# First projection units over scaled x, with the shift added later as one number per column

## The chip, the cores and the metric

The kernel runs on the 8 cores of one Trainium2 chip, as eight copies of one program. Each core owns 64 of the 512 tokens and computes them from its own causal window of the sequence; nothing is exchanged between cores. Every core reads the whole weights from HBM. The metric is device time in microseconds of the slowest core, as the median of several executions.

## The reference, cut to what matters

The whole is one layer of an encoder block: a mixer of two head groups (softmax attention with a forget gate, and a gated delta rule), then a channel mixer. The change touches only the start, where the modulation is made and applied:

```python
cond = jax.nn.silu(c)
mod = cond @ w_ada + b_ada                       # 2048 -> 6 * 2048
sh_m, sc_m, ga_m, sh_f, sc_f, ga_f = split(mod, 6)
h = rms_norm(x, norm_mix_pre) * (1 + sc_m) + sh_m
proj = h @ w_in                                  # all q, k, v, gates of both head groups
...                                              # conv of width 4, SiLU, attention, delta rule, w_out
x = x + ga_m * rms_norm(y, norm_mix_post)
...                                              # the same again around w_up, conv, w_down
```

`w_ada` has 2048 rows and 12288 columns (100 MB in f32). Its first 2048 columns give the shift of the mixer, the next 2048 its scale. All is f32; matrix products with weights are done as three products of a high and a low part (`hi*hi + hi*lo + lo*hi`), both in the format fp32r.

## The kernel before, in words

**Layout.** Activations stand with the features on the partitions: `xnT` is 16 blocks (k = 0 to 15) of 128 features by 512 tokens, and `x_hi`, `x_lo` are its two parts. Weights are loaded in pieces of 1 MB. A weight piece of 128x2048 is split in two parts of 128x1024: ScalarE (ACT) copies the high part (`hi(part)`, L1075), VectorE (DVE) subtracts it for the low part (`lo(part)`, L1540), and TensorE (PE) uses both.

**The first phase** (here: up to the first conv, L1682) makes h and, with it, the first six column groups of the projection: four k heads and two v heads of the delta rule, 6 MB of `w_in` (`("w", 0)` to `("w", 5)`, cut in 12 parts), and the gate logits (`fab`, 24 columns, in bank G0). Since a column group sums over all 16 feature blocks, PE works block by block: the four k heads and two v heads keep six banks open. A block k can be used as soon as its h is there.

h needs shift and scale of its features, and these are 4096 columns of `w_ada`, 32 MB. They come in four quarters. Quarter q takes the 512 shift columns and the 512 scale columns of the features 512q to 512q+511 (`ADA_GROUPS`), in 8 loads of 1 MB (each of them two DMAs of 512 KB). DVE multiplies each 128x1024 slice by one number per partition and adds it up (`ada`, L1578 and L1580: 16 instructions in a quarter). Then PE sums over the partitions (L639, 8 columns), DVE adds `b_ada` and makes the scale (L1555, L1605, L1606), and for each of four blocks ACT scales `xnT` (L1109), DVE adds the shift (L1599, with `mask_b` so that padded tokens stay zero), ACT copies the high part `x_hi` (L1118) and GpSimd (POOL) subtracts it for `x_lo` (L1477).

**Orders.** All DMAs of `w_ada` and `w_in` are issued by SyncE (SP) in one order, `MIX_LOADS`, into 11 slots of 1 MB (`MIX_SLOT`); before a slot is written again SP waits for the step that read it last, and everything behind waits with it. DVE's order in the first phase is `A_ORDER`. ACT's and PE's are written out. The x tile (4 MB) is loaded by ACT's own queue; small vectors, masks and rows that are broadcast to all partitions by POOL's queue. At the start ACT takes the squares of x, one `Ln` and `Exp` for the root, multiplies x (L1093), and PE transposes (L572) with ACT evacuating (L1097).

**After the first phase** DVE runs the convs of the six heads (`conv`, L1682 and L1686, four instructions each), ACT their SiLU and squares, PE the next units of the projection (`feature_unit`, L591 to L595, `token_unit`, L610 to L614), each of which waits for its `lo`. At 273.4 us the first of eight steps of the delta rule begins, woven with more projection and with the remaining 68 MB of `w_ada`. From about 900 us on it is the channel mixer, over 140 MB of weights.

## Time and profile before

| what | us |
|---|---|
| median of 3 runs | 1353.28 (1349.17 to 1353.54) |
| the profiled execution, its own time | 1355.32 |
| its span on the slowest core (core 3) | 1353.3 |
| span of the 8 cores | 1340.3 to 1353.3 |
| first `ada` on DVE | 36.9 |
| first conv on DVE | 205.9 |
| first step of the delta rule on DVE | 273.4 |

The table of stretches is the way in: it cuts the span at these three points and says how busy each engine and the DMA engines were between them. All times of the trace are of core 3, counted from the start of its span.

### The profile page before, as it was taken

To read this page: it belongs to the slowest core of one execution; us is meant where nothing else is said; L and a number is where in the kernel's file an instruction comes from. 1 tells how busy PE (TensorE), PEld (TensorE's weight loads), DVE (VectorE), ACT (ScalarE), POOL (GpSimd) and SP (SyncE) were. 2 spreads that over 40 slices of the span, in tenths; PEclk is the share of its full clock that TensorE was granted. 3 is DMA by queue.
4 is the path that set the end of the run, shared out by engine and by line. 5 is a ranking of instruction groups with operands and counts; after the bars stand their busy time and mean duration, and the time that the engine had idled before them with its cause. 6 is when DMAs were issued, how large, how long until landed. Compare 5 with 4: busy or idle time off the path is not lost. (4 is left out here: it accounts for less than half of the span.)

```text
span 1353.3 us, 14621 instructions; the slowest of 8 cores (1340.3 to 1353.3 us)
## 1 busy us (share of the span) xinstructions
PE 1126.4 (83%) x5438; PEld 835.1 (62%) x5438; DVE 1041.5 (77%) x1323; ACT 681.7 (50%) x864; POOL 228.4 (17%) x154
## 2 busy tenths in 40 slices
PE   0476669798989898899888977997998989797976
PEld 0365557677867777787776765655555555554553
DVE  0578868867886866767847767587899999989896
ACT  2622226646445363422223113586776777676766
POOL 2011110021312213134211000000121222222210
PEclk9876779899999999999989888997998999999988
DMA  9898952736565554657567986899999999999991
GB/s 219 265 273 273 297 155 76 201 114 215 166 203 148 187 186 142 203 148 205 175 197 248 285 270 206 255 311 325 321 336 327 331 324 329 335 334 327 324 357 69
DMA packets 149254, 326.82 MB, mean 241 GB/s; under 512 B 6098, under 2 KB 61570, under 8 KB 142974
## 3 DMA queue, kind: packets, MB, share of 16 engines
q1 hardware_dynamic: 146560, 316.06, 72.9%
q0 software_dynamic: 2016, 5.60, 2.6%
q10 hardware_dynamic: 608, 4.23, 0.9%
q8 instruction: 43, 0.70, 0.2%
q14 instruction: 27, 0.22, 0.1%
HBM read 325.31 MB, written 0.56 MB: 241 GB/s over the span
## 5 line engine op out<-in xcount | busy, mean ns | idle before, releaser
L1075 ACT ACTIVATE w_hi<-raw 128x1024 fp32r<-128x1024 f32 x164 | 169.2, 1053 | 151.9 <-DMA raw<-w_in 125.7
L1540 DVE TENSOR_TENSOR w_lo<-raw,w_hi 128x1024 fp32r<-128x1024 f32 x160 | 205.7, 1300 | 40.7 <-ACT w_hi L1075 39.9
L1540 DVE TENSOR_TENSOR w_lo<-raw_ffn,w_hi 128x1024 fp32r<-128x1024 f32 x159 | 213.2, 1365 | 16.7 <-ACT w_hi L1075 15.7
L1075 ACT ACTIVATE w_hi<-raw_ffn 128x1024 fp32r<-128x1024 f32 x176 | 183.9, 1057 | 68.3 <-PE acc L1033 26.7
L591 PE MATMUL acc<-x_hi,w_hi 128*128 128x512 f32 x416 | 173.9, 418 | 10.3 <-DVE w_lo L1540 9.9
L593 PE MATMUL acc<-x_lo,w_hi 128*128 128x512 f32 x416 | 173.1, 416 | 0.0
L595 PE MATMUL acc<-x_hi,w_lo 128*128 128x512 f32 x416 | 170.7, 410 | 0.0
L1580 DVE SCALAR_TENSOR_TENSOR ada_one<-raw,cond,ada_one 128x1024 f32<-128x1024 f32 x97 | 130.1, 1342 | 25.4 <-DMA raw<-w_ada 22.6
L1049 PE MATMUL G<-w_hi,hid 128*128 128x512 f32 x176 | 81.3, 462 | 26.7 <-DVE w_lo L1540 23.0
L1500 POOL TENSOR_TENSOR work<-work,cst 128x512 f32<-128x512 f32 x48 | 74.2, 1553 | 165.3 <-PE G L621 108.4
L591 PEld LDWEIGHTS acc<-x_hi,w_hi 128*128 128x128 f32 x416 | 81.9, 197 | 29.1 <-issue 13.4
L595 PEld LDWEIGHTS acc<-x_hi,w_lo 128*128 128x128 f32 x416 | 81.5, 196 | 15.1
L593 PEld LDWEIGHTS acc<-x_lo,w_hi 128*128 128x128 f32 x416 | 81.9, 197 | 14.2 <-issue 0.5
L1528 POOL TENSOR_TENSOR w_lo<-raw_ffn,w_hi 128x1024 fp32r<-128x1024 f32 x17 | 43.4, 2555 | 241.3 <-ACT w_hi L1075 241.3
L1031 PE MATMUL acc<-w_hi,h_hi 128*66 128x512 f32 x176 | 71.6, 407 | 11.4 <-DVE w_lo L1540 8.7
L1050 PE MATMUL G<-w_lo,hid 128*128 128x512 f32 x176 | 76.1, 433 | 0.0
L1225 ACT ACTIVATE work<-G 128x512 f32<-128x512 f32 x40 | 23.8, 595 | 99.9 <-PE G L572 99.9
L621 PE MATMUL G<-work 128*128 128x128 f32 x432 | 58.0, 277 | 15.9 <-POOL work L1508 12.1
L1032 PE MATMUL acc<-w_lo,h_hi 128*66 128x512 f32 x176 | 70.5, 401 | 0.0
L1843 DVE TENSOR_TENSOR work<-work,G 128x256 f32<-128x256 f32 x40 | 16.8, 419 | 69.8 <-PE G L829 69.7
L1033 PE MATMUL acc<-w_hi,h_lo 128*66 128x512 f32 x176 | 70.3, 399 | 0.0
L1049 PEld LDWEIGHTS G<-w_hi,hid 128*128 128x128 f32 x176 | 36.5, 207 | 54.0 <-DVE w_lo L1540 39.3
(372 smaller groups left out, 2337.5 us busy)
## 6 DMA issues: line engine op xcount, KB each, us to landing
raw<-w_ada SPq DMA_DIRECT2D x62, 1024.0 KB, 6.1
raw_ffn<-w_up SPq DMA_DIRECT2D x52, 1024.0 KB, 22.0
raw<-w_in SPq DMA_DIRECT2D x49, 1024.0 KB, 6.9
raw_ffn<-w_down SPq DMA_DIRECT2D x26, 1024.0 KB, 24.1
raw<-w_up SPq DMA_DIRECT2D x20, 1024.0 KB, 21.8
kv<-w_ada SPq DMA_DIRECT2D x32, 512.0 KB, 11.0
raw<-w_ada SPq DMA_DIRECT2D x24, 512.0 KB, 11.2
raw_ffn<-w_out SPq DMA_DIRECT2D x10, 1024.0 KB, 17.6
```

Of the source, the lines that this page charges most:

```text
L591: mm(acc[u % 2][:, :], hi[:, c], xs(x_hi, k), start=k == 0, stop=False)
L593: mm(acc[u % 2][:, :], hi[:, c], xs(x_lo, k), start=False, stop=False)
L595: last = mm(acc[u % 2][:, :], lo[:, c], xs(x_hi, k), start=False, stop=k == KB - 1)
L1031: mm(dst, xt(h2_hi, k), hi, start=k == 0, stop=False)
L1032: mm(dst, xt(h2_hi, k), lo, start=False, stop=False)
L1033: last = mm(dst, xt(h2_lo, k), hi, start=False, stop=k == KB - 1)
L1049: mm(G[q][:, :], lhs, part_at(w_hi, part)[:, c], start=p == 0 and kk == 0, stop=False)
L1050: last = mm(G[q][:, :], lhs, part_at(w_lo, part)[:, c], start=False, stop=p == NB - 1 and kk == 4 * n - 1)
L1075: A(part_at(w_hi, part), src_of(part), ACT.Copy).then_inc(S["hi_ready"], 1)
L1500: TT(heads(Upb[l % 2]), heads(Up_t), over_heads(cs(C_MU + P * (l + 1))), ALU.mult).then_inc(S["upb_ready"], 1)
L1540: TT(part_at(w_lo, part), src_of(part), part_at(w_hi, part).bitcast(F32), ALU.subtract)\
L1580: ins = STT(total, src, cond[:, k:k + 1], total, ALU.mult, ALU.add)
```

## The change

- **Split in two.** The quarters hold only scale columns: `ADA_GROUPS` now begins with four groups of 512 columns (4 loads each, one DMA per load, cut in four slices of 128x512), and then two groups of 1024 shift columns (8 loads each, two slices of 128x1024).
- **Scaled x first.** ACT scales `xnT` and copies `x_hi` at once (`scaled`), POOL makes `x_lo`, and the first units and the gate logits accumulate over scaled x without the shift.
- **The shift as a number per column.** Since (xs + mask * shift) @ W = xs @ W + mask * (shift @ W), DVE needs shift @ W for the six column groups: the same six pieces of `w_in` are loaded a second time (`("b", 0)` to `("b", 5)`, 6 MB) and multiplied and added up like `w_ada` (`bias`), for the gate columns by `gate_bias`. PE sums over the partitions (`bias_sums`, ahead of the last part), DVE takes the seven numbers (`take_bias`), and `add_bias` adds them to a bank ahead of its conv.
- **Back to h.** Later units need h, so `turn_to_h(k)` adds the two parts up, adds the shift, and ACT and POOL split anew: 16 more `x_hi` and 16 more `x_lo`. The blocks 12 to 15 come after the second conv.
- **Start.** x is loaded first, on SP's queue; the constants come in two DMAs, the five broadcasts of small vectors later. The root is taken block by block, x is no longer multiplied: PE multiplies by a diagonal matrix of 1/root in place of transposing, and ACT and DVE each evacuate half.

DVE's order at the end of the first phase, up to the first conv, before: the last loads of quarter 3, the scale, and the four blocks.

```order
L1580 SCALAR_TENSOR_TENSOR gate<-raw,cond,gate 128x1024 x4
L1580 SCALAR_TENSOR_TENSOR gate<-kv,cond,gate 128x1024 x2
L1555 TENSOR_TENSOR mod<-nb,vec 128x2x4
L1605 TENSOR_SCALAR s_mix<-mod 128x4
L1606 TENSOR_TENSOR s_mix<-s_mix,vec 128x4
L1599 SCALAR_TENSOR_TENSOR xnT<-work,mod,xnT 128x512
L1540 TENSOR_TENSOR w_lo<-kv,w_hi 128x1024
L1599 SCALAR_TENSOR_TENSOR xnT<-work,mod,xnT 128x512 x2
L1540 TENSOR_TENSOR w_lo<-kv,w_hi 128x1024
L1599 SCALAR_TENSOR_TENSOR xnT<-work,mod,xnT 128x512
L1540 TENSOR_TENSOR w_lo<-raw,w_hi 128x1024
```

The same place in the changed kernel, from the taking of the second shift group to the first addition of a bias (L1692 is `bias`, L1675 and L1676 `turn_to_h`, L1606 `lo`, L1712 `add_bias`).

```order
L1617 TENSOR_TENSOR mod<-nb,vec 128x8
L1692 SCALAR_TENSOR_TENSOR ada_two<-kv,mod,ada_two 128x512 x8
L1675 TENSOR_TENSOR xnT<-x_hi,x_lo 128x512
L1676 SCALAR_TENSOR_TENSOR xnT<-work,mod,xnT 128x512
...
L1606 TENSOR_TENSOR w_lo<-kv,w_hi 128x1024
L1692 SCALAR_TENSOR_TENSOR ada_two<-raw,mod,ada_two 128x256 x8
L1692 SCALAR_TENSOR_TENSOR ada_two<-raw,mod,ada_two 128x512 x4
L1700 TENSOR_TENSOR qn<-fab_raw,mod 128x384
L1701 TENSOR_REDUCE sq<-qn 128x24
L1606 TENSOR_TENSOR w_lo<-kv,w_hi 128x1024
L1707 COPY st<-nb 128x7
L1712 SCALAR_TENSOR_TENSOR acc<-work,st,acc 128x512
```

Scale and first use of the blocks have left this place; the bias sums, a second pass over the blocks and an addition ahead of the conv stand there now.

SP's order at the end of the first phase in the changed kernel (the second loads of `w_in`; "waits lo_ready" in the second row is for the low part that reads the slot last, `lo(11)`).

```order
L557 DMA kv<-w_in 128x4x512 [waits ada_step]
L557 DMA raw<-w_in 128x8x256 [waits lo_ready]
L557 DMA kv<-w_in 128x4x512 [waits ada_step] x2
L557 DMA raw<-w_in 128x8x256 [waits ada_step]
L557 DMA raw<-w_in 128x4x512 [waits ada_step]
L557 DMA kv<-w_in 128x16x128 [waits lo_ready]
```

Five of the six second loads, and the next unit's weights, now stand behind a wait for DVE's `lo(11)`.

ACT's order at the start of the first phase, before and then after: in the changed kernel all four scalings and splits of a quarter stand together (L1161, L1164), and the high part of the next weight (L1125) behind them.

```order
L1075 ACTIVATE w_hi<-raw 128x1024 x2
L1109 ACTIVATE xnT<-xnT,s_mix 128x512 x3
L1118 ACTIVATE x_hi<-xnT 128x512
L1109 ACTIVATE xnT<-xnT,s_mix 128x512
L1118 ACTIVATE x_hi<-xnT 128x512 x3
```

```order
L1125 ACTIVATE w_hi<-raw 128x1024
L1161 ACTIVATE xnT<-xnT,s_mix 128x512 x4
L1164 ACTIVATE x_hi<-xnT 128x512 x4
L1125 ACTIVATE w_hi<-raw 128x1024 x2
```

Before, two high parts were ready ahead of a quarter; now one is, and the second comes eight instructions later.

The diff, cut to its core:

```diff
-ADA_GROUPS = [(q, 4 + q) for q in range(4)] + [(sl, sl + 1) for sl in range(8, 24, 2)]
-N_FIRST = 4
+ADA_GROUPS = [(4 + q,) for q in range(4)] + [(0, 1), (2, 3)] + [(sl, sl + 1) for sl in range(8, 24, 2)]
+N_FIRST = 6
+A_TEXT = """ada:0-3 mods:0 lo:0-2 ada:4-7 mods:1 lo:3-4 ada:8-11 mods:2 lo:5 ada:12-15 mods:3 lo:6
+    ada:16-18 lo:7 ada:19-22 lo:8 ada:23-25 lo:9 take:4 turn:0-3 ada:26-27 lo:10 ada:28-29 turn:4-7 ada:30-31
+    lo:11 b:0-1 take:5 b:2-3 turn:8-11 lo:12 b:4-5 fabb:0 lo:13 bsum:0"""
...
+MIX_LOADS = [("ada", n) for n in range(4)] + [("w", 0), ("w", 1)]
+MIX_LOADS += [("ada", n) for n in range(4, 8)] + [("w", 2)]
+MIX_LOADS += [("ada", n) for n in range(8, 12)] + [("w", 3), ("w", 4)]
+MIX_LOADS += [("ada", n) for n in range(12, 16)] + [("w", 5)]
+MIX_LOADS += [("ada", n) for n in range(16, 32)] + [("b", n) for n in range(6)]
...
+A_SUMS = {(1, 1): 8, (3, 0): 12, (4, 0): 16, (6, 0): 24, (8, 1): 32}
+A_BIAS = (11, 0)
...
+            for b in range(4):
+                sp.dma_start(x_tok[b], xw[b * P:(b + 1) * P, :]).then_inc(S[f"x_in{b}"], 16)
...
@@ PE: feature_unit, first_part
+                        if u == 0:
+                            pe.wait_ge(S["h_ready"], KB + k + 1)
...
+                    ada_sums(A_SUMS.get((part, i), 0))
+                    if (part, i) == A_BIAS:
+                        bias_sums()
...
@@ ACT
+            hi(0)
+            scaled(0)
+            for p in range(1, 5):
                 hi(p)
+            scaled(1)
+            hi(5)
+            scaled(2)
+            scaled(3)
+            for p in range(6, 10):
+                hi(p)
+            shifted(0, 4)
+            hi(10)
+            shifted(4, 8)
+            hi(11)
+            shifted(8, 12)
+            hi(12)
+            hi(13)
+            act.wait_ge(S["fab_biased"], 1)
...
                 if h == 0:
+                    shifted(12, 16)
                     hi(14)
...
@@ POOL
-            for k in range(KB):
-                pool.wait_ge(S["h_hi_done"], k + 1)
+            for k2 in range(2 * KB):
+                k = k2 % KB
+                pool.wait_ge(S["h_hi_done"], k2 + 1)
                 TT(xs(x_lo, k), xs(xnT, k), xs(x_hi, k).bitcast(F32), ALU.subtract).then_inc(S["h_ready"], 1)
...
@@ DVE
+            def turn_to_h(k):
+
+                v.wait_ge(S["w_used"], 3 * (k // 4 + 1))
+                ch(TT(xs(xnT, k), xs(x_hi, k).bitcast(F32), xs(x_lo, k).bitcast(F32), ALU.add))
+                STT(xs(xnT, k), mask_b, mod[:, k:k + 1], xs(xnT, k), ALU.mult, ALU.add).then_inc(S["h_shifted"], 1)
...
+                if at < 6:
+                    ch(add_bias(src[:, :], at))
...
-            lo(12)
             run(conv("k", 0), CONV)
-            lo(13)
+            v.wait_ge(S["fab_done"], 1)
+            add_bias(G[0][0:NFAB, :], 6, NFAB).then_inc(S["fab_biased"], 1)
             run(conv("k", 1), CONV)
+            for k in range(12, 16):
+                turn_to_h(k)
             lo(14)
```

## Rows read from the trace of the kernel before

**Rows 1.** Stretches of the span: busy time (count) of each engine, clock, DMA share, GB/s.

```profile
0.00:36.90 36.90, 1.78 (x6) 1.11 (x6) 1.07 (x4) 12.60 (x15) 8.17 (x19) 1.00 0.92 229
36.90:205.90 169.00, 110.30 (x441) 90.91 (x442) 123.47 (x109) 53.02 (x69) 25.89 (x19) 0.77 0.81 247
205.90:273.40 67.50, 58.41 (x245) 45.67 (x244) 60.09 (x105) 42.24 (x56) 0.79 (x1) 0.95 0.54 155
273.40:900.00 626.60, 560.82 (x3102) 455.71 (x3101) 444.43 (x525) 248.28 (x367) 115.97 (x85) 0.95 0.65 200
900.00:1353.00 453.00, 395.11 (x1648) 241.75 (x1646) 412.48 (x585) 325.54 (x360) 77.59 (x30) 0.94 0.94 311
```

**Rows 2.** Waits in 36.9 to 205.9: who waited for what, total us, times, longest.

```profile
DVE mod L1555 <- PE nb L639: 14.3, 4, 3.7
DVE kv L1682 <- PE G L703: 8.2, 1, 8.2
```

**Rows 3.** The start: instructions in order, start, duration, idle before and its cause.

```profile
19.34 1.33 PE L670 MATMUL G<-cst,work 128*128 128x128 f32 x5 [2.30 <-DMA work<-norm_ffn_post]
36.88 0.75 DVE L1578 TENSOR_SCALAR ada_one<-raw,cond 128x1024 f32<-128x1024 f32 x1 [19.51 <-DMA raw<-w_ada]
38.82 3.77 PE L572 MATMUL G<-cst,kv 128*128 128x128 f32 x16 [18.15 <-ACT kv L1093]
```

**Rows 4.** Groups of DVE instructions in 36.9 to 205.9, by form: busy us, mean ns.

```profile
L1580 DVE SCALAR_TENSOR_TENSOR gate<-kv,cond,gate 128x1024 f32<-128x1024 f32 x20 | 27.5, 1374 | 2.4 <-DMA kv<-w_ada 1.6
L1599 DVE SCALAR_TENSOR_TENSOR xnT<-work,mod,xnT 128x512 f32<-128x512 f32 x16 | 20.2, 1265 | 3.2 <-ACT xnT L1109 3.2
L1580 DVE SCALAR_TENSOR_TENSOR ada_one<-kv,cond,ada_one 128x1024 f32<-128x1024 f32 x11 | 16.1, 1468 | 0.6
L1580 DVE SCALAR_TENSOR_TENSOR gate<-raw,cond,gate 128x1024 f32<-128x1024 f32 x10 | 15.1, 1507 | 4.2 <-DMA raw<-w_ada 3.7
L1580 DVE SCALAR_TENSOR_TENSOR ada_one<-raw,cond,ada_one 128x1024 f32<-128x1024 f32 x11 | 14.1, 1284 | 5.4 <-DMA raw<-w_ada 5.0
L1580 DVE SCALAR_TENSOR_TENSOR ada_one<-raw_early,cond,ada_one 128x1024 f32<-128x1024 f32 x8 | 10.3, 1285 | 5.3 <-DMA raw_early<-w_ada 3.5 <-issue 1.7
L1540 DVE TENSOR_TENSOR w_lo<-kv,w_hi 128x1024 fp32r<-128x1024 f32 x5 | 6.1, 1216 | 0.0
```

**Rows 5.** DVE and POOL in order of time: start, duration; the blocks of quarter 0, two later.

```profile
75.13 1.80 DVE L1599 SCALAR_TENSOR_TENSOR xnT<-work,mod,xnT 128x512 f32<-128x512 f32 x1
77.63 2.40 DVE L1580 SCALAR_TENSOR_TENSOR gate<-raw,cond,gate 128x1024 f32<-128x1024 f32 x1
79.95 0.74 DVE L1599 SCALAR_TENSOR_TENSOR xnT<-work,mod,xnT 128x512 f32<-128x512 f32 x1
134.27 10.74 DVE L1580 SCALAR_TENSOR_TENSOR ada_one<-kv,cond,ada_one 128x1024 f32<-128x1024 f32 x8
...
294.96 0.41 DVE L1843 TENSOR_TENSOR work<-work,G 128x256 f32<-128x256 f32 x1
75.12 1.26 POOL L1477 TENSOR_TENSOR x_lo<-xnT,x_hi 128x512 fp32r<-128x512 f32 x1 [33.85 <-ACT x_hi L1118]
77.67 1.27 POOL L1477 TENSOR_TENSOR x_lo<-xnT,x_hi 128x512 fp32r<-128x512 f32 x1 [1.29 <-ACT x_hi L1118]
```

**Rows 6.** A group of DVE's in 205.9 to 273.4, by form, as in Rows 4.

```profile
L1692 DVE TENSOR_TENSOR kv<-kv,sq 128x512 f32<-128x512 f32 x1 | 0.7, 680 | 0.0
```

**Rows 7.** ACT in order of time in the first quarter's blocks.

```profile
68.40 2.00 ACT L1075 ACTIVATE w_hi<-raw 128x1024 fp32r<-128x1024 f32 x2 [6.72 <-DMA raw<-w_in]
72.57 1.95 ACT L1109 ACTIVATE xnT<-xnT,s_mix 128x512 f32<-128x512 f32 x3 [2.17 <-DVE s_mix L1606]
74.43 0.61 ACT L1118 ACTIVATE x_hi<-xnT 128x512 fp32r<-128x512 f32 x1
```

**Rows 8.** DMA between 36.9 and 205.9, by queue, and the landing of w_ada.

```profile
q1 hardware_dynamic: 25419, 41.40, 79.4%
...
kv<-w_ada SPq DMA_DIRECT2D x32, 512.0 KB, 11.0
```

More of the change, by code:

```diff
@@ L191, in ada_full, with ada_blocks, ada_steps_to @@
 def ada_full(n):
-    return n // 8
+    return n // 4 if n < 16 else 4 + (n - 16) // 8
+def ada_blocks(n):
+    return range(4 * (n % 4), 4 * (n % 4) + 4) if n < 16 else range(2 * (n % 8), 2 * (n % 8) + 2)
+def ada_steps_to(n):
+    return sum(len(ada_blocks(m)) for m in range(n + 1))
 class Chain:
@@ L388, in mix_dmas @@
         def mix_dmas(slot, end):
-            dmas = [2 if m < ("ada", N_ADA0) and m[0] == "ada" else 1 for m in MIX_LOADS]
-            return sum(dmas[a] for a in range(end) if MIX_SLOT[a] == slot)
+            return MIX_SLOT[:end].count(slot)
         def mix_landed(at):
@@ L407, in landed, with bias_blocks, bias_steps_to @@
             return ring_in[slot], 16 * (earlier + RING_SLOT[:wn - W_RING + 1].count(slot))
+        def bias_blocks(n):
+            row = n // 3 * 8
+            if n % 3 == 1:
+                return range(row, row + 8)
+            return range(row + n % 3 // 2 * 4, row + n % 3 // 2 * 4 + 4)
+        def bias_steps_to(n):
+            return sum(len(bias_blocks(m)) for m in range(n + 1))
         def src_of(part):
@@ L664, in turn_x @@
                     if idx >= 2:
-                        pe.wait_ge(S["xn_ready"], idx - 1)
-                    turn(G[2 + idx % 2], x_tok[b][:, k4 * 512:(k4 + 1) * 512]).then_inc(S["xt_done"], 1)
+                        pe.wait_ge(S["xn_dve" if idx % 2 else "xn_act"], idx // 2)
+                    for h in range(GRP):
+                        last = mm(G[2 + idx % 2][:, h * P:(h + 1) * P], x_tok[b][:, (4 * k4 + h) * P:(4 * k4 + h + 1) * P],
+                                  x_diag[b], start=True, stop=True)
+                    last.then_inc(S["xt_done"], 1)
             pe.wait_ge(S["rows_in2"], 9 * 16)
@@ L1570, in ada @@
                             if k == 0:
-                                before = [m for m in range(g) if ada_acc[m] is ada_acc[g]]
+                                before = [m for m in range(g) if ada_room[m] & ada_room[g]]
                                 if before:
@@ new lines, in _, with bias @@
+            bias_steps = 0
+            def bias(n):
+                nonlocal bias_steps
+                v.wait_ge(*mix_landed(MIX_AT["b", n]))
+                total, ks = (bias_v, bias_blocks(n)) if n % 3 == 1 else (bias_k, bias_blocks(n))
+                width = 2048 // len(ks)
+                for i, k in enumerate(ks):
+                    src = mix_place(MIX_AT["b", n])[:, i * width:(i + 1) * width]
+                    if k == 0:
+                        ins = TS(total, src, mod[:, k:k + 1], None, ALU.mult)
+                    else:
+                        v.wait_ge(S["bias_step"], bias_steps)
+                        ins = STT(total, src, mod[:, k:k + 1], total, ALU.mult, ALU.add)
+                    ins.then_inc(S["bias_step"], 1)
+                    bias_steps += 1
@@ L1601, in mix_scale, with add_bias @@
+            def add_bias(bank, n, rows=P):
+                v.wait_ge(S["bias_taken"], 1)
+                return STT(bank, mask_b[0:rows], st[0:rows, 16 + n:17 + n], bank, ALU.mult, ALU.add)
             def mix_scale(first, end):
@@ L1624, in _ @@
                     mix_scale(4 * n, 4 * n + 4)
-                elif kind == "shift":
-                    shift(n)
+                elif kind == "take":
+                    ada_take(n + 1)
+                    v.wait_ge(S["ada_taken"], taken)
+                elif kind == "turn":
+                    turn_to_h(n)
+                elif kind == "b":
+                    bias(n)
+                elif kind == "fabb":
+                    gate_bias()
+                elif kind == "bsum":
+                    take_bias()
                 else:
```

201 lines of the change are left out of this document (108 added, 93 removed).

## The prediction

> **What bounds the kernel now.** I read the stretches first [rows 1]. From 900 us on the DMA engines are 94% busy at 311 GB/s: that part follows the weights and starts when the mixer ends. From 273.4 to 900 us PE is busy 560.8 of 626.6 us. The change leaves both alone, so a delay or a gain at 273.4 us should reach the end whole. What the change can move lies in the first two stretches. In 36.9 to 205.9 us no engine is full: PE 110 of 169 us, DVE 123.5, DMA 0.81. So I read the waits there [rows 2]. DVE stands idle 45.5 us (169.0 - 123.5): 14.3 for PE's sums over the partitions (4 times 3.6), 8.2 at the end for PE's last products, the rest in pieces for DMAs and ACT. The chain is a loop: 8 loads, DVE, PE sum, ACT, DVE, ACT, POOL, PE, four times. In 205.9 to 273.4 us DVE is busy 60.1 of 67.5 us: it is the bound there, with PE (58.4) close.
>
> The change breaks the loop, since PE gets its blocks after 16 MB of `w_ada` in place of 32. What then is late next? I make a ledger of DVE, the fullest engine next to the DMA, from its first `ada` to the first conv.
>
> **Start: no gain for DVE.** Before, it begins at 36.9 us, when the first load has landed behind x [rows 3]. Now it first evacuates half of the turned x. PE cannot turn before the small vectors are in: its five transposes of them start at 19.3 us [rows 3], on DMAs of a queue that does not move; with less traffic beside them I say 16 to 18. Four blocks of x follow, 16 products each in 3.8 us [rows 3], with ACT's squares and roots between them: I say 4 x 4.4 us. So DVE's first `ada` is at 35.5 us (31 to 38). Its loads are no limit: x, small ones and the first four loads are 9 MB, in by 39 us at 229 GB/s [rows 1], and DVE wants the fourth at 45.
>
> **DVE's work up to the first conv.**
> - 64 slices of 128x512 of `w_ada` in place of wide ones: 0.745 us each, as the undisturbed 128x512 of the same form [rows 5], 47.7 us.
> - 32 slices of 128x1024: 1.285 us [rows 4], 40.0 us (two are plain products of 0.74). Before, all were wide: 64 slices, 80 us. Narrow ones add 8 us for nothing, 32 fixed parts of some 0.2 us.
> - 14 low parts at 1.216 us [rows 4]: 17.0 (before 13).
> - 12 blocks turned to h: 0.68 + 0.745 us [rows 6, 5], 17.1. Before, 16 shifts of 0.745, 11.9 us.
> - The bias, new: four loads of 4 x 0.745, two of 8 x 0.42 (a 128x256, [rows 5]), 18.6 us.
> - Small ones (vectors, gate columns, scales): 5.2 us.
>
> Sum 145.6 us. Between dependent instructions there are about 0.058 us (8 in 10.74, [rows 5]); 130 of them, 7.5 us.
>
> **The lock with POOL.** A 128x512 on DVE takes 1.80 us when it starts with POOL's `x_lo`, 0.74 alone; a 128x1024 takes 2.40 in place of 1.285 [rows 5]. Over the stretch, 16 shifts cost 20.2 in place of 11.9 us, and the 60 additions of `ada` 83 in place of 77: 14 us for 16 `x_lo`, 0.9 each [rows 4]. Each of POOL's subtractions simply stops DVE. Now there are 28 in this stretch. Those of quarters 0 and 3 fall mostly in waits of DVE; I count 20, or 18 us (0 to 25). The Trainium skill (SBUF — State Buffer, "Who interferes with whom") has it as a rule: a DVE instruction with two SBUF inputs contends with a GpSimd instruction that reads SBUF, and one with at most one SBUF input doesn't. By this the convs and the bias additions, which read a PSUM bank and one tile, would go free of it, and only the turned blocks and low parts would pay; the trace of before has no POOL work beside a conv, so no row shows that half.
>
> **DVE's waits up to the first conv.**
> - Each scale still ends in a wait for PE's sum, now of 4 columns in place of 8: half of 3.6 us [rows 2], four times, 7.5 us. The two shift groups are taken later and cost none.
> - `lo(1)` stands behind four scalings and four splits on ACT, at 0.65 and 0.61 us [rows 7], plus its own high part: DVE, with `lo(0)` done in 1.2, waits 5. The same at `lo(6)`, again 5.
> - The second loads: SP's wait for `lo(11)` stands ahead of five of them, and the weights of the next unit too. A load lands in 6 to 11 us [rows 8]; b 0 covers 3, so 3 are open.
> - DMA lateness elsewhere 3, PE's bias sums 1.
>
> 24.5 us (12 to 35). The waits of before that go: 8.2 for PE's last block, and most for DMAs.
>
> **The sum.** 35.5 + 145.6 + 7.5 + 18 + 24.5 = 231 us for the first conv, against 205.9: 25 us later. PE doesn't bind: its last gate before the bias is the second shift group, at about 192 us by the same ledger; it then has 3.6 us of sums and 80 products at 0.23 us, and stands waiting for the bias sums at 214 to 219.
>
> **205.9 to 273.4 us**, where DVE is full and every addition counts. Seven bias additions of 0.745 us, 5.3 with their gaps [rows 5]; blocks 12 to 15 turned, 5.9; their four `x_lo`, 3.6 (0 to 4); `lo(14)` behind ACT's last split and high part, 1.7; less one low part done earlier, 1.2. This gives 15; I take 14, since a little falls in the 7 us of idle (9 to 16). ACT's convs of head 1 wait behind `shifted(12, 16)`, and PE's first unit waits for blocks 12 to 15, but both are covered by DVE's own delay. SP's ring of weights is paced by `lo` and shifts with it.
>
> Together +39 us. The profiled execution took 1355.3 us, giving 1394; it stands 2 us above the median of the runs shown, so 1392.
>
> **What the loads would allow.** To the last second load there are 44 MB of weights in place of 38, x, constants and small ones: about 52 MB. Before, q1 moved 41.4 MB in the stretch at 79.4% of the engines' time [rows 8], so 308 GB/s while busy, and 52 MB take 169 us. The last would land at 172 to 181 us, 2 to 10 us before the ledger needs it even if nothing on DVE waited.
>
> **The rivals.**
> - *The loads set the pace (faster).* DVE keeps up and the first conv comes 7 us after the last load, at 188: 18 us earlier. The second stretch gives back 9 to 14. Time 1355.3 - 18 + 10 - 2 = about 1345; it ends below before if the first conv starts before some 192 us. For it: DMA share 0.81 [rows 1], the loop gone. Against: the ledger's work and start alone make 35.5 + 145.6 + 7.5 = 189 us, and then lock and waits must both be near nothing, though the lock is in the trace. Chance 0.09. The Trainium skill says on the same page ("A bandwidth-pool intuition that's wrong") that HBM is almost always the end-to-end bottleneck; by that this rival would be the rule, and here the trace has the DMA engines 19% idle where DVE's share is 73%, so it is open from the rows of before.
> - *The lock doesn't grow.* Were narrow slices not stopped, or POOL always in DVE's waits, 18 + 3.6 us go: +17, 1370. Against: L1599 is narrow and is stopped. Chance 0.13.
> - *The queues that were lengthened bite more.* If SP's wait, the broadcasts that now come in mid-stream and PE's restarts at a low granted clock (0.77 on average in this stretch, [rows 1]) each cost 6 us more, 1410. Chance 0.14.
> - *The change does what it says but within 0.3%* (about what a measurement can tell from no change): gains of 25 us in waits against the ledger. Chance 0.04.
> - The forecast, 1378 to 1402: 0.60.
>
> **How the numbers follow.** Lower bounds together (start 31, lock 10, waits 12) put the first conv at 206 and, with +9, the time at 1362; upper ones (38, 25, 35, +16) at 1414. Below 1358 lie the faster rival and the unchanged one, 0.13, and above 1412 some 0.05. Slower by over 0.3% has 0.87.
>
> **What would show it.** In the changed kernel's profile: DVE's first `ada` at 31 to 38 us; the first conv at 220 to 240; DVE busy over 85% between them and DMA share under 0.8; `mod` waits for PE near 1.9 us; a wait of some 5 us at `lo(1)` and at `lo(6)`; 128x512 slices at 0.75 us, and 1.8 where POOL works; PE idle ahead of its last part; the first step at 305 to 320 us, and nothing regained behind it. A first conv before 195 us with the DMA share above 0.9 would refute the ledger, and so would a second stretch that grows by less than 5 us.

## The result, and the profile after

| | before | after |
|---|---|---|
| median, us | 1352.05 (1349.17 to 1353.54, 4 runs) | 1400.17 (1396.34 to 1403.28, 4 runs) |
| profiled execution, its time / its span | 1355.32 / 1353.3 (core 3) | 1403.28 / 1401.3 (core 0) |
| first `ada` on DVE, mean of the cores | 32.7 (29.3 to 36.9) | 37.1 (35.8 to 38.3) |
| first conv, mean | 198.9 (195.4 to 205.9) | 230.6 (229.1 to 232.2) |
| first step of the delta rule, mean | 264.4 (260.9 to 273.8) | 309.9 (308.2 to 311.6) |
| span, mean of the cores | 1345.9 | 1393.3 |

After stands to before as 1.0353, interval 1.0314 to 1.0391: 48 us slower. The marks are the starts of the first `ada`, the first conv and the first 128x512 of the delta rule (L1640, L1806, L1931 in the numbering of after) on each core. Between the cores of after they spread by 3 us, while the end of the span varies by 15 us; so I compare kernels by them, and by the ratio second. Between the cores of before the first conv spreads by 10 us (195.4 to 205.9), so a difference of 2 or 3 us between two means of that kernel says little. Some executions fall into a slower state, with a lower granted clock on one die, and no ratio uses them.

The stretches of after, core 0 (busy time and count of PE, PE's weight loads, DVE, ACT, POOL, then clock, DMA share, GB/s), answer to [rows 1]:

```profile
0.00:37.60 37.60, 19.44 (x134) 18.41 (x134) 8.08 (x19) 16.29 (x23) 7.98 (x17) 1.00 0.92 265
37.60:231.40 193.80, 102.63 (x393) 84.50 (x394) 165.58 (x188) 40.47 (x59) 50.06 (x33) 0.71 0.79 239
231.40:310.90 79.50, 63.87 (x243) 47.75 (x242) 71.92 (x118) 46.95 (x62) 7.32 (x5) 0.86 0.42 121
310.90:960.00 649.10, 577.08 (x3146) 465.19 (x3145) 455.84 (x547) 258.09 (x382) 117.85 (x85) 0.95 0.65 200
```

Read DVE first, the third pair: it is busy 165.6 of 193.8 us up to the first conv, 85% in place of 73%. PE has less to do than before and stands idle 91 us, and the DMA share has fallen. In the second stretch DVE is busy 71.9 of 79.5 us. The third looks as it did: clock 0.95, 0.65, 200 GB/s.

The waits of after between 37.6 and 231.4 us (who waited for what, total, times, longest) answer to [rows 2]:

```profile
DVE w_lo L1606 <- ACT w_hi L1125: 11.8, 3, 5.7
PE nb L752 <- DVE sq L1701: 11.0, 1, 11.0
DVE mod L1617 <- PE nb L674: 7.5, 4, 2.0
DVE st L1707 <- PE nb L755: 1.9, 1, 1.9
DVE gate L1642 <- DMA raw<-w_ada: 0.6, 1, 0.6
```

DVE hardly waits for data any more (0.6 us). It waits for its own partners: 7.5 us for PE's sums, 11.8 us at three low parts for ACT. PE in turn waits 11.0 us for the bias totals just ahead of the first conv: the engine that the change set free stands at the end.

The groups of DVE in the same stretch, each form apart (busy us, mean ns), answer to [rows 4]:

```profile
L1642 DVE SCALAR_TENSOR_TENSOR gate<-raw,cond,gate 128x512 f32<-128x512 f32 x14 | 17.7, 1261 | 0.6
L1642 DVE SCALAR_TENSOR_TENSOR gate<-raw,cond,gate 128x1024 f32<-128x1024 f32 x8 | 14.1, 1766 | 0.8 <-DMA raw<-w_ada 0.6
L1642 DVE SCALAR_TENSOR_TENSOR gate<-kv,cond,gate 128x512 f32<-128x512 f32 x16 | 12.0, 752 | 0.8
L1676 DVE SCALAR_TENSOR_TENSOR xnT<-work,mod,xnT 128x512 f32<-128x512 f32 x12 | 11.7, 978 | 0.4
L1675 DVE TENSOR_TENSOR xnT<-x_hi,x_lo 128x512 f32<-128x512 f32 x12 | 11.5, 958 | 0.0
...
L1606 DVE TENSOR_TENSOR w_lo<-raw,w_hi 128x1024 fp32r<-128x1024 f32 x6 | 9.5, 1589 | 4.5 <-ACT w_hi L1125 4.5
...
L1692 DVE SCALAR_TENSOR_TENSOR ada_two<-kv,mod,ada_two 128x512 f32<-128x512 f32 x11 | 8.3, 752 | 0.5
L1692 DVE SCALAR_TENSOR_TENSOR ada_two<-raw,mod,ada_two 128x256 f32<-128x256 f32 x15 | 7.3, 484 | 0.5
```

The first and the third group are the same instruction on the same shape, 1261 and 752 ns: eight of the first 14 start beside POOL's `x_lo`, at 1590 to 1673 ns, and the others take 752. The excess of each group's mean over the undisturbed one, times its count, gives 21.7 us in all.

### The profile page after: what moved, and what is told of

Its sections match the earlier page's. It is cut to its first block and busy times, and to the rows that moved or that the text cites. A ratio compares the mean times of both kernels' runs of the same rounds, so it can differ in the third digit from the quotient of the medians.

```text
span 1401.3 us, 14893 instructions; the slowest of 8 cores (1386.1 to 1401.3 us)
## 1 busy us (share of the span) xinstructions
PE 1144.4 (82%) x5516; PEld 850.2 (61%) x5516; DVE 1104.2 (79%) x1431; ACT 675.7 (48%) x869; POOL 258.8 (18%) x170
## 3 DMA queue, kind: packets, MB, share of 16 engines
q1 hardware_dynamic: 146864, 326.55, 72.5%
## 5 line engine op out<-in xcount | busy, mean ns | idle before, releaser
L1606 DVE TENSOR_TENSOR w_lo<-raw,w_hi 128x1024 fp32r<-128x1024 f32 x158 | 209.7, 1342 | 50.1 <-ACT w_hi L1125 49.8
L1125 ACT ACTIVATE w_hi<-raw 128x1024 fp32r<-128x1024 f32 x162 | 167.0, 1053 | 158.7 <-DMA raw<-w_in 119.8
L1606 DVE TENSOR_TENSOR w_lo<-raw_ffn,w_hi 128x1024 fp32r<-128x1024 f32 x159 | 210.7, 1351 | 15.5 <-ACT w_hi L1125 14.7
L1125 ACT ACTIVATE w_hi<-raw_ffn 128x1024 fp32r<-128x1024 f32 x176 | 183.9, 1058 | 73.7 <-PE acc L1083 25.9
L626 PE MATMUL acc<-x_hi,w_hi 128*128 128x512 f32 x416 | 176.5, 424 | 15.9 <-DVE w_lo L1606 13.8
L1642 DVE SCALAR_TENSOR_TENSOR ada_one<-raw,cond,ada_one 128x1024 f32<-128x1024 f32 (+1 forms) x96 | 128.2, 1335 | 19.9 <-DMA raw<-w_ada 17.0
L1536 POOL TENSOR_TENSOR x_lo<-xnT,x_hi 128x512 fp32r<-128x512 f32 x32 | 53.9, 1710 | 159.3 <-ACT x_hi L1170 92.0
```

Of the source, the lines that this page charges most:

```text
L626: mm(acc[u % 2][:, :], hi[:, c], xs(x_hi, k), start=k == 0, stop=False)
L1125: A(part_at(w_hi, part), src_of(part), ACT.Copy).then_inc(S["hi_ready"], 1)
L1606: TT(part_at(w_lo, part), src_of(part), part_at(w_hi, part).bitcast(F32), ALU.subtract)\
L1642: ins = STT(total, src, cond[:, k:k + 1], total, ALU.mult, ALU.add)
```

## The experiments

Marks are the mean of the cores, from the profiled execution of each run. In most of these runs some cores were granted a lower clock than in the result above, and a kernel pays for that behind the first step: in e5 two cores at 0.89 took 1096 and 1105 us there, the other six, at 0.92, 1073 to 1091. So the marks tell more than the ratio. For e7 no ratio is on record.

| run | kernel | first `ada` | first conv | first step | ratio to before |
|---|---|---|---|---|---|
| | before | 32.7 | 198.9 | 264.4 | 1 |
| | after | 37.1 | 230.6 | 309.9 | 1.0353 |
| e1 | after, second loads of 32 KB | 36.9 | 230.4 | 310.3 | 1.0384 (1.0311 to 1.0458) |
| e2 | after, little bias work | 36.8 | 219.5 | 298.5 | 1.0299 (1.0233 to 1.0366) |
| e3 | after, POOL reads nothing | 36.7 | 214.0 | 290.5 | 1.0181 (1.0100 to 1.0262) |
| e4 | after, ACT's order | 36.6 | 225.1 | 304.0 | 1.0354 (1.0289 to 1.0418) |
| e5 | after, x copied by ACT | 32.0 | 228.9 | 308.0 | 1.0435 (1.0388 to 1.0482) |
| e6 | after, one piece ahead | 36.8 | 227.5 | 307.5 | 1.0391 (1.0275 to 1.0506) |
| e7 | e4, e5 and e6 together | 31.8 | 224.6 | 304.1 | none (1394.7 and 1408.2 us) |
| e11 | e7, loads in that order | 31.9 | 223.2 | 302.7 | 1.0303 (1.0200 to 1.0406) |
| e10 | after, second stretch cut | 36.7 | 230.6 | 304.5 | 1.0365 (1.0310 to 1.0421) |
| e8 | before, small loads late | 26.6 | 201.4 | 267.0 | 1.0048 (1.0000 to 1.0097) |
| e9 | before, POOL reads nothing | 31.8 | 189.7 | 255.0 | 0.9896 (0.9842 to 0.9950) |
| e12 | before, `x_lo` by DVE | 32.3 | 193.6 | 259.0 | 0.9955 (0.9916 to 0.9993) |

**e1, e2: loads or DVE?**

```diff
-                sp.dma_start(dst, src.rearrange("(k p) c -> p k c", p=P)).then_inc(mix_landed(at)[0], 16)
+                if kind == "b":
+                    sp.dma_start(dst[:, 0, 0:64], src[0:P, 0:64]).then_inc(mix_landed(at)[0], 16)
+                    return
```

> The changed kernel with the six second loads of w_in cut from 1 MB to 32 KB each; DVE's work on them stays, on what the slots held, so the bias numbers are not those of the reference. Theory (DVE's own work sets the first conv): DVE never waited for a second load, so the first conv stays at 231 us (within 1) and the time within 2 us of the changed kernel's 1400. Rival (the loads set the pace): 6 MB at some 300 GB/s less, the first conv 15 to 20 us earlier, time 1380 to 1385.

Six MB less changed nothing: first conv 230.4 against 230.6, first step 310.3 against 309.9. DVE's work is the same to 0.1 us, and the DMA share of the stretch falls from 0.79 to 0.71:

```profile
37.20:230.40 193.20, 104.42 (x393) 85.63 (x394) 165.48 (x188) 40.56 (x59) 50.05 (x33) 0.71 0.71 207
```

The loads don't set the pace of the changed kernel. The time of this run, 1409 us, missed the expected 1400: behind the first step it took 1089.8 us in the mean, 6 more than after, at a clock of 0.898 in place of 0.912. In e2 the loads stay and the work goes: of each second piece only the first slice is multiplied.

```diff
-                    ins.then_inc(S["bias_step"], 1)
-                    bias_steps += 1
+                    ins.then_inc(S["bias_step"], len(ks))
+                    bias_steps += len(ks)
+                    break
```

> The changed kernel with all second loads, but DVE multiplies only the first slice of each (6 slices in place of 32), so the bias numbers are not those of the reference. Theory: 12 slices of 128x512 at 0.79 and 14 of 128x256 at 0.51 us go, 16.6 us, if the second loads land in time; they were issued at 172 to 191 us and take 6 to 12 us, the last lands near 203, so at most 2 us of waits come in: first conv at 215 to 218, time 1383 to 1387. Rival (loads): first conv still at 228 to 231, time 1398 to 1400.

DVE's busy time on core 0 falls by 16.9 us (26 instructions), and the first conv comes 11.1 us earlier. The other 6 show where the next things stand, as waits of DVE that weren't there:

```profile
DVE xnT L1675 <- PE G L744: 4.4, 1, 4.4
DVE ada_one L1642 <- DMA kv<-w_ada: 2.2, 1, 2.2
DVE gate L1642 <- DMA raw<-w_ada: 1.8, 1, 1.8
```

The first conv came at 219.5 us, 1.5 outside the theory's range and far from the rival's: DVE is the bound, but PE and the loads stand only some 5 us behind it.

**e3: the contention.** POOL writes zeros in place of `x_lo`, at the same places, and reads nothing.

```diff
-                TT(xs(x_lo, k), xs(xnT, k), xs(x_hi, k).bitcast(F32), ALU.subtract).then_inc(S["h_ready"], 1)
+                nc.gpsimd.memset(xs(x_lo, k).bitcast(F32), 0.0).then_inc(S["h_ready"], 1)
```

> The changed kernel with POOL's 32 subtractions for x_lo replaced by fills of the same tiles with zeros: the low part of x is left out of all products. A fill reads nothing from SBUF. Theory (each subtraction of POOL stops DVE, 21.7 us by the trace up to the first conv and some 5 behind it): DVE's instructions beside POOL take 0.75 and 1.285 us again, the first conv comes 18 to 22 us earlier (209 to 213), the first step 23 to 27 us, time 1373 to 1378. Rival (DVE's long instructions beside POOL have another cause, such as the banks or ACT's writes): less than 5 us.

The same groups of DVE, core 0, up to the first conv:

```profile
L1642 DVE SCALAR_TENSOR_TENSOR gate<-raw,cond,gate 128x512 f32<-128x512 f32 x14 | 10.5, 752 | 2.4 <-DMA raw<-w_ada 1.9
L1642 DVE SCALAR_TENSOR_TENSOR gate<-raw,cond,gate 128x1024 f32<-128x1024 f32 x8 | 10.3, 1284 | 0.7 <-DMA raw<-w_ada 0.4
...
L1676 DVE SCALAR_TENSOR_TENSOR xnT<-work,mod,xnT 128x512 f32<-128x512 f32 x12 | 9.0, 752 | 0.4
```

Every form is back at its undisturbed time, and DVE's busy time fell from 165.6 to 144.2 us: 21.4, the 21.7 that the excess gave. The first conv gained 16.6 us and the first step 19.4, less than the 18 and 23 that I had expected at least, since DVE's waits for DMAs grew from 0.6 to 8.3 us on core 0. The ratio fell from 1.0353 to 1.0181, but this is not all contention: the run was also 5.6 us shorter behind the first step (1077.8 against 1083.4 in the mean), where none of the `x_lo` stand. That PE multiplies zeros now is no cause of the earlier conv: PE's busy time up to it is 103.1 us in the mean of the cores, against 103.7. The Trainium skill (SBUF — State Buffer, "Who interferes with whom") says that a DVE instruction with two SBUF inputs contends with a GpSimd instruction that reads SBUF, not with one that only writes it. The rows agree: POOL has 28 subtractions in the stretch of one kernel (47.4 us) and 28 fills at the same places in the other (14.8 us), and beside the fills no instruction of DVE is longer.

**e4: ACT's order.** ACT rounds the second piece ahead of the scaling of the first quarter, and the seventh ahead of the scaling of the last.

```diff
             hi(0)
+            hi(1)
             scaled(0)
-            for p in range(1, 5):
+            for p in range(2, 5):
                 hi(p)
             scaled(1)
             hi(5)
             scaled(2)
+            hi(6)
             scaled(3)
```

> The changed kernel with the high parts hi(1) and hi(6) put ahead of the four scalings and splits on ACT, nothing else. Theory: DVE's waits of 4.5 us at lo(1) and 5.7 at lo(6) go; since DVE is then at work beside more of POOL's subtractions, 1 to 3 us of them come back as longer instructions: first conv 7 to 9 us earlier (222 to 224), time 1391 to 1393. Rival (these waits only cover a later one, for a load or for PE): under 3 us.

DVE's wait for ACT fell from 11.8 to 5.0 us: the 5.7 at `lo(6)` went, and of the 4.5 at `lo(1)` 3.4 came back at `lo(2)`. The first conv moved by 5.5 us, less than the expected 7 to 9, the first step by 5.9. The time did not follow (1.0354): behind the first step this run took 1087 us on average, 4 more than after, at a clock of 0.904 in place of 0.912. The expected 1391 to 1393 was wrong, and the gain is shown at the two marks only.

**e5: the start.** ACT makes all sixteen copies of the turned x.

```diff
-                for k4 in (0, 2):
+                for k4 in range(4):
                     act.wait_ge(S["xt_done"], 4 * b + k4 + 1)
...
-                if b:
-                    x_odd(b - 1)
-            x_odd(3)
```

> The changed kernel, all computed, with all sixteen copies of the transposed x made by ScalarE instead of half of them by VectorE. In the changed kernel the first accumulation of w_ada stands on VectorE behind its last copy of x (37.0 us) and starts at 37.6 us, with its data there. Theory (VectorE's queue sets the start and every us at its head is a us at the first conv): the first accumulation starts at 30 to 32 us on all cores, the first conv moves from 230.6 (mean of the cores) to 224 to 226, the first loop step from 309.9 to 303 to 305. Rival 1 (the pieces of w_in, which ScalarE rounds only after it has copied x, hold VectorE at its first low part): the wait at the second low part grows from 4.5 to about 10 us and the first conv stays at 229 to 231. Rival 2 (the loads hold VectorE as soon as it is earlier): DMA waits of 4 to 6 us stand in front of the accumulations, and the first conv stays at 229 to 231.

DVE began 5.1 us earlier and reached the first conv 1.7 us earlier. Rival 2 comes nearest; what it named is in DVE's waits on core 0, where there had been 0.6 us for DMAs:

```profile
DVE ada_one L1641 <- DMA kv<-w_ada: 3.2, 2, 2.0
DVE gate L1641 <- DMA raw<-w_ada: 2.1, 3, 1.1
...
DVE ada_one L1641 <- DMA raw_early<-w_ada: 1.4, 1, 1.4
```

**e6, e7, e11: the waits for PE, and the three repairs together.**

```diff
-A_TEXT = """ada:0-3 mods:0 lo:0-2 ada:4-7 mods:1 lo:3-4 ada:8-11 mods:2 lo:5 ada:12-15 mods:3 lo:6
+A_TEXT = """ada:0-4 mods:0 lo:0-2 ada:5-8 mods:1 lo:3-4 ada:9-12 mods:2 lo:5 ada:13-16 mods:3 lo:6
...
```

> The changed kernel, all computed, with one more piece of w_ada accumulated ahead of each of the four conditioning vectors, so that VectorE has 4 to 5 us of work of its own while TensorE sums the previous totals. Theory (the 7.5 us that VectorE waits at the four vectors, and the 5.7 us at the low part that ScalarE rounds late, are bare time on the path): these waits vanish, and the first conv comes at 223 to 225 instead of 230.6 (mean of the cores), the first step at 302 to 304 instead of 309.9. Rival (the vectors come 4 to 5 us later for ScalarE and TensorE each time, and the low parts then wait for ScalarE's high parts): the waits only change their name, first conv at 229 to 231.

> The changed kernel, all computed, with three repairs together: ScalarE rounds the second and the seventh piece of w_in before it scales x (alone this took 5.5 us off the first conv, mean of the cores), ScalarE makes all copies of x, and one more piece of w_ada stands ahead of each conditioning vector. Theory (VectorE is the bound and the three gains are each bare): they add up, 5.5 + 6 + 6 = 17 us, first conv at 212 to 215 instead of 230.6, first step at 291 to 294 instead of 309.9, time 16 us under the changed kernel's. Rival (the loads are the next bound: 46 MB in the stretch came at 271 GB/s where VectorE was fastest, which is 170 us): VectorE waits 6 to 10 us for pieces of w_ada, first conv at 219 to 223.

In e6 the waits at `mods` are gone, and 3.1 of their 7.5 us arrived at the first conv, between theory and rival. On core 0 two waits for DMAs, 6.4 us, stand in their place; the 4.5 and 5.7 us for ACT's high parts stayed. In e7 the three repairs gave 6.0 us, in place of the expected 17 and of the 10.3 that they gave one by one (5.5, 1.7, 3.1); that is a little less than its rival had. One wait stood out, for the fifth piece of `w_ada`, which the loads bring behind the first two of `w_in`:

```profile
54.78 0.48 DVE L1641 TENSOR_SCALAR ada_one<-raw,cond 128x512 f32<-128x512 f32 x1 [8.33 <-DMA raw<-w_ada]
```

So e11 also loads the pieces in the order in which DVE takes them.

```diff
-MIX_LOADS = [("ada", n) for n in range(4)] + [("w", 0), ("w", 1)]
-MIX_LOADS += [("ada", n) for n in range(4, 8)] + [("w", 2)]
+MIX_LOADS = [("ada", n) for n in range(5)] + [("w", 0), ("w", 1)]
+MIX_LOADS += [("ada", n) for n in range(5, 9)] + [("w", 2)]
...
```

> The changed kernel, all computed, with the three repairs of e7 and the list of loads put in the order in which VectorE now takes the pieces (the fifth piece of w_ada is loaded ahead of the first two of w_in, and so on). With the repairs alone VectorE waited 8.3 us for that fifth piece, which landed at 54.8 us behind the two of w_in, and the first conv came at 224.6 (mean of the cores) instead of the 213 of a plain sum. Theory (that loss is the order of the loads, not their volume): the wait goes, no other of over 3 us takes its place, first conv at 214 to 218, first step at 293 to 298. Rival (the volume: 46 MB at the 238 to 260 GB/s of these runs are 177 to 193 us, so VectorE cannot finish before about 215 to 225 however the pieces stand): the wait of 8 us appears in front of other pieces, first conv at 222 to 226.

That wait fell to 1.4 us, and the first conv came at 223.2 us: the rival's figure. Seven waits for DMAs, none behind 121 us, now make 13.8 us; the three longest:

```profile
43.76 3.12 DVE L1643 SCALAR_TENSOR_TENSOR ada_one<-raw_early,cond,ada_one 128x512 f32<-128x512 f32 x4 [2.28 <-DMA raw_early<-w_ada]
...
74.30 0.49 DVE L1641 TENSOR_SCALAR gate<-kv,cond 128x512 f32<-128x512 f32 x1 [2.34 <-DMA kv<-w_ada]
...
103.01 5.16 DVE L1643 SCALAR_TENSOR_TENSOR gate<-raw,cond,gate 128x512 f32<-128x512 f32 x4 [4.51 <-DMA raw<-w_ada]
```

The rival's reason, the volume of all 46 MB, can't be the whole of it: e3 had the same volume in before a first conv at 214.0. What fits both is that the pieces of the first 120 us come hardly sooner than DVE wants them, so that what DVE gains ahead of them is lost there, while e3 gains behind them too. This is argued from the waits, not shown. Whether their rate holds them, or the slots, which DVE itself sets free, wasn't tried.

**e10: the second stretch.** The additions of `add_bias` to the five banks behind the first, and all but 8 columns of the shift in blocks 12 to 15, are left out.

```diff
-                if at < 6:
+                if at < 1:
                     ch(add_bias(src[:, :], at))
...
-                turn_to_h(k)
+                v.wait_ge(S["w_used"], 12)
+                ch(TT(xs(xnT, k), xs(x_hi, k).bitcast(F32), xs(x_lo, k).bitcast(F32), ALU.add))
+                STT(xs(xnT, k)[:, 0:8], mask_b[:, 0:8], mod[:, k:k + 1], xs(xnT, k)[:, 0:8], ALU.mult,
+                    ALU.add).then_inc(S["h_shifted"], 1)
```

> The changed kernel, with VectorE's work on the shift between the first conv and the first loop step cut down: the six additions of the bias behind the first one are left out (6 x 0.74 = 4.4 us), and the second operation of each of the last four turns of x covers 8 of 512 columns (3.9 us becomes about 0.3), so the last four k-blocks lack their shift. Theory (VectorE is busy 90% of that stretch, and every us of it counts): the stretch shortens from 79.4 (mean of the cores) to 71 to 72.5, the first conv stays at 230 to 231, the first step comes at 301 to 303. Rival (TensorE's scores or ScalarE's high parts are close behind): 75 to 78, first step at 305 to 308.

The stretch shortened from 79.3 to 73.9 us, by 5.4. I had expected 71 to 72.5 us, and what was wrong is my price of the edit: the gate columns' addition stays, so five went and not six, and the four narrow instructions took 1.8 us and not 0.3. DVE's busy time on core 0 fell by 5.6 us (71.9 to 66.3), and 5.4 arrived. The narrow ones show the contention in its plainest form. DVE and POOL of e10, core 0, in order of time:

```profile
241.04 0.23 DVE L1832 SCALAR_TENSOR_TENSOR xnT<-work,mod,xnT 128x8 f32<-128x8 f32 x1
241.18 1.79 DVE L1831 TENSOR_TENSOR xnT<-x_hi,x_lo 128x512 f32<-128x512 f32 x1
243.01 1.14 DVE L1832 SCALAR_TENSOR_TENSOR xnT<-work,mod,xnT 128x8 f32<-128x8 f32 x1
...
241.14 2.98 POOL L1536 TENSOR_TENSOR x_lo<-xnT,x_hi 128x512 fp32r<-128x512 f32 x2 [22.96 <-ACT x_hi L1170]
```

On 8 columns an instruction takes 0.23 us alone and 1.14 beside POOL: a stop does not shrink with the instruction. The row fits a wait for POOL's own instruction to end: the 1.14 us end at 244.15, and POOL's second subtraction ends at 244.12.

**e8, e9, e12: the kernel before.** e8 moves the five broadcasts of small vectors behind POOL's fourth `x_lo`.

```diff
-            for k, name in enumerate(("fox_forget_bias", "gdn_dt_bias", "gdn_A_log")):
...
                 TT(xs(x_lo, k), xs(xnT, k), xs(x_hi, k).bitcast(F32), ALU.subtract).then_inc(S["h_ready"], 1)
+                if k == 3:
+                    for i, name in enumerate(("fox_forget_bias", "gdn_dt_bias", "gdn_A_log")):
...
```

> The kernel before, all computed, with five small broadcast loads (gate biases and gains, 128 rows each, many small packets) moved from the head of GpSimd's queue to behind its fourth low part of x. In the kernel before the queues move only 56 to 59 GB/s between 24 and 30 us, and VectorE's first accumulation starts at 29.3 to 36.9 us, by core. Theory (the small packets hold the loads at the start, and the start of VectorE's work is on the path): first accumulation at 25 to 28 us on all cores, first conv from 199.0 (mean of the cores) to 192 to 195, and the same 4 to 7 us at the end. Rival (the start is set by the loads' volume, or the time comes back at the later loads): first accumulation up to 3 us earlier, first conv at 197 to 200, time within 0.3% of before.

The first `ada` came 6.1 us earlier and the first conv 2.5 us later: both theories missed, the rival by less. The 2.5 us are within the spread of the cores (194.8 to 207.7 here, 195.4 to 205.9 in before), so what is shown is that the early start brought nothing. Behind it DVE waits for the next pieces, 13.6 us before the first scale on core 0 (9.8 in before), and 8.9 us more at one piece at 95.9 us:

```profile
DVE ada_one L1582 <- DMA raw_early<-w_ada: 9.3, 3, 3.2
DVE ada_one L1582 <- DMA raw<-w_ada: 4.3, 3, 2.4
...
95.87 2.61 DVE L1582 SCALAR_TENSOR_TENSOR gate<-kv,cond,gate 128x1024 f32<-128x1024 f32 x2 [8.89 <-DMA kv<-w_ada]
```

e9 is the edit of e3 on the kernel before.

> The kernel before, with GpSimd writing zeros in place of the sixteen low parts of x (they are left out of the computation; the zeros keep their place and order, but read nothing from SBUF). In the kernel before the longer instructions of VectorE beside those sixteen (gates 1.8 to 2.2 us where 1.3 stand alone, shift columns 1.78 where 0.75) make some 12 us of its busy time before the first conv. Theory (in the kernel before VectorE is not the bound there: it waits for w_ada and for TensorE, and the first conv itself waits 8.0 us for TensorE): busy time falls by 12, the first conv moves by 0 to 4 us from its mean of 199.0, the time by under 0.4%. Rival (the contention is on the path before as well as after): first conv at 187 to 190, and the change's price through contention is only the difference of two large terms.

I had been sure of the first and the rival is right: first conv 9.2 us earlier, first step 9.5. The time is 1.0% less, some 4 us of it behind the first step (1077.5 against 1081.5). DVE is busy 74% of that stretch and yet most of the stops lie on the path. They fall among the shifts of each quarter, for which ACT waits: on core 0 its wait for them went from 23.7 to 12.3 us. The zeros are also written faster than the differences (0.55 us in place of 1.56), and PE's wait for `x_lo` fell from 13.8 to 11.5 us, so some 2 of the 9 us may not be contention.

That suggests a kernel: if POOL's subtractions lengthen DVE's instructions by 14.7 us, DVE can make them itself for 11. e12 computes all that before does.

```diff
+                elif kind == "x_lo":
+                    v.wait_ge(S["h_hi_done"], n + 1)
+                    TT(xs(x_lo, n), xs(xnT, n), xs(x_hi, n).bitcast(F32), ALU.subtract).then_inc(S["h_ready"], 1)
...
-            for k in range(KB):
-                pool.wait_ge(S["h_hi_done"], k + 1)
-                TT(xs(x_lo, k), xs(xnT, k), xs(x_hi, k).bitcast(F32), ALU.subtract).then_inc(S["h_ready"], 1)
```

> The kernel before, all computed, with the sixteen low parts of x subtracted by VectorE (each one item of its order behind its shift column, so that ScalarE's high part is there) instead of by GpSimd, which then reads no SBUF in that stretch. On GpSimd they lengthen VectorE's instructions beside them by 14.7 us in all on core 0, and with zeros written in their place the first conv came 9.3 us earlier (mean of the cores, 189.7 against 199.0). On VectorE sixteen subtractions of 128x512 cost 16 x 0.69 = 11.0 us, and none of its instructions is stopped. Theory (VectorE pays for GpSimd's subtractions at least what its own would cost): its busy time before the first conv falls by about 4 us, TensorE has each low part some 0.9 us sooner, and the first conv comes at 194 to 198, the time at 0.9965 to 0.999 of before. Rival (the subtractions now stand between the accumulations and wait for ScalarE, 0.3 to 0.8 us each): first conv at 199 to 204, the time 0 to 0.4% over before.

First conv 193.6 in place of 198.9, first step 259.0 in place of 264.4: just ahead of the theory's 194 for the first conv. The ratio is 0.9955 (0.9916 to 0.9993), a gain of under 1% whose interval only just leaves out no change. The groups of DVE on core 0 up to the first conv:

```profile
L1577 DVE SCALAR_TENSOR_TENSOR gate<-kv,cond,gate 128x1024 f32<-128x1024 f32 x20 | 25.7, 1284 | 2.6 <-DMA kv<-w_ada 1.8
...
L1596 DVE SCALAR_TENSOR_TENSOR xnT<-work,mod,xnT 128x512 f32<-128x512 f32 x16 | 12.0, 748 | 3.2 <-ACT xnT L1109 3.2
L1626 DVE TENSOR_TENSOR x_lo<-xnT,x_hi 128x512 fp32r<-128x512 f32 x16 | 11.0, 685 | 0.0
```

Sixteen instructions more, with no wait ahead of them, and DVE's busy time is still 5.0 us less than in before (118.3 against 123.3 us): against [rows 4], the shifts take 748 ns in place of 1265 and the gates 1284 in place of 1374.

## Why the prediction was right, and where a size was off

The ledger of DVE, term by term, against core 0 of after:

| term | forecast | measured |
|---|---|---|
| first `ada` | 35.5 (31 to 38) | 37.6 |
| work without stops | 145.6 | 143.9 (165.6 busy less 21.7) |
| gaps | 7.5 | 6.4 (28.2 idle less the waits) |
| lock with POOL | 18 (0 to 25) | 21.7; e3 took 21.4 away |
| waits | 24.5 (12 to 35) | 21.8 |
| first conv | 231 | 231.4 |
| second stretch | +14 | +13.9 (65.4 to 79.3, means) |
| end | +39 | +48 |

The first conv is met to 0.4 us, which is partly luck: the terms miss by up to 3.7 us, and the misses cancel.

- *The bound moved to DVE.* Right: e1 took the loads away for nothing, e2 and e3 took work and stops away and had 11.1 and 16.6 us for it. The rival of the loads fell; still the loads are near, since new waits for DMAs stand in e5, e6, e7 and e11 where a repair had made DVE earlier. The Trainium skill (SBUF — State Buffer, "A bandwidth-pool intuition that's wrong") holds that HBM, and not SBUF, is almost always the end-to-end bottleneck; in this stretch the trace does not agree, with a share of 0.79 for the DMA engines and 0.2 us for 6 MB less.
- *The work.* A 128x256 took 0.484 us and not 0.42, a 128x512 0.752 and not 0.745. The busy time is 1.7 us below the forecast all the same, since the records of two instructions in a row overlap (one starts at 159.39 and takes 0.75, the next starts at 160.06) and busy time counts the overlap once.
- *The lock.* This term was too small: 20 stops of 0.9 us, 18 us, were forecast. Beside the 28 subtractions 23 instructions of DVE were lengthened on core 0, by 0.6 to 1.15 us, 0.95 in the mean, 21.7 us. The rival that it doesn't grow fell with e3.
- *The waits.* PE's sums 7.5, as said; `lo(1)` 4.5 and `lo(6)` 5.7, where I had 5 and 5. A third, 1.65 us at `lo(12)`, was not foreseen. The 3 us for the second loads and the 3 us for late DMAs were too much: 0.6 us in all. I had put SP's wait for `lo(11)` ahead of five second loads, in the section on the change too; what reads that slot last is the sixth piece of `w_in`, whose last part is `lo(10)`. SP issued that load at 173.3 us and the last at some 193, and DVE, which began with them at 194.2, waited for none.
- *PE stands ready.* Right: its last product ahead of the bias starts at 216.1 us, inside the 214 to 219, and it waited 11.0 us for the bias totals, up to 227.4.
- *The second stretch.* 13.9 against 14. The rows of after in order of time: turns 7.7 us, six additions 4.4 (the seventh is ahead of the mark), the wait for ACT 1.65. e10 shows that it is DVE's time that counts.
- *What the queues cost.* The rival of 1410 named SP, the broadcasts and PE's restarts. SP's part was nothing; the other two weren't tried apart.

- *Convs beside POOL.* The prediction said that no row of before shows them. The trace has some, behind the first step; the last section shows those of after.

**The step that was mis-sized** is the baseline: the 25 us against 205.9, and the 39 us on top of the profiled execution. The marks themselves were forecast to 2 us (231 and 312.4, measured 231.4 and 310.9). But the profiled core 3 of before was the latest of the eight at both marks, 205.9 against a mean of 198.9 and 273.8 against 264.4, while its end is only 7.4 us behind the mean. Against the mean the change costs 31.7 us at the first conv, 45.5 at the first step and 47.4 at the end. What I had missed is in the start: "no gain for DVE" holds for core 3, whose first load landed at 36.9 us; on four of the cores it was there at 29 to 31, so the new start comes 4.4 us later on average. A different error lies behind the first step: I let the end follow in the 1079.9 us of core 3, and core 0 of after took 1090.4, the slowest of eight (1077.8 to 1090.4; before 1079.3 to 1086.5). On average 1.9 us were lost there, 1083.4 against 1081.5, so nothing was regained, as said; why the first four cores of after are longer behind the step than the others stays open.

What stands behind the 31.7 us at the first conv is known one by one only: 7.4 are contention (16.6 us in after less 9.2 in before), and taken out of after the bias work gives 11.1 us, ACT's order 5.5, PE's sums 3.1 and the late start 1.7. These need not add up, as e7 shows. The narrow slices and the turns were not tried; by the rows above the narrow slices cost some 7 us of DVE's time (an estimate: 32 times the difference of 2 x 0.752 and 1.284).

## What to carry to other kernels

Work that GpSimd takes over from VectorE isn't free when both read SBUF: compare the length of VectorE's same instruction beside it and alone, times the count, with what VectorE would need to do the work itself. Make a ledger of the fullest engine up to each mark, and take the baseline of each mark as the mean of all cores, since the slowest core of one run may be late for a reason that the change removes or that another run doesn't have. And an engine freed of a wait gains only up to the next thing that is late, which here stood 5 us behind: three repairs that gave 10.3 us one by one gave 6.0 together, and 7.4 with the loads put in order.
